# The gate projection of a hybrid encoder layer as Strassen products of half size

## The edit

Only the gates are computed in another way. The 1024 x 1024 activations `h` are seen as four quadrants a11, a12 (the first 512 tokens) and a21, a22 (the last 512), and each pair of gate chunks (1024 weight columns) as four quadrants b11 to b22 of 512 x 512. Strassen's scheme forms the four result quadrants from seven products m1 to m7 of 512 x 512 x 512, for each of three pairs; each product is 4 token tiles of 4 k-tiles x 3 matmuls. Five of the seven weight operands are sums of quadrants. Pool forms these sums in two instructions of 128 x 1024, ScalarE rounds them and VectorE forms the rest, one product ahead. The five sums of activation quadrants are formed once: Pool sums the lo parts, VectorE the hi parts and then both, ScalarE rounds, VectorE forms the rest. Results are joined in SBUF tiles `c11`, `c22` and `c_21_12`: ScalarE copies m1, m2 and m3 there, VectorE adds the others, ScalarE applies the sigmoid in SBUF, and SyncE sends them. Weight quadrants arrive as loads of 1 MB into the tiles `B`. `rope` is now called twice in a row behind the blocks, with a row tile for each; the keys are loaded in the last pair, and `prepare` runs at the last but one product.

```diff
-    NCHUNK, NROW = 7, 8 + 8 * 7
+    NROW, NPAIR = 16, 3
...
+    VA_SLOTS = (3, 4, 5, 1)
...
+    KINDS = ("m1", "m2", "m6", "m4", "m3", "m7", "m5")
+    NPROD = 7 * NPAIR
+    SUM_OF = {"m1": ("b11", "b22", ALU.add), "m6": ("b11", "b12", ALU.add), "m4": ("b21", "b11", ALU.subtract),
+              "m3": ("b12", "b22", ALU.subtract), "m7": ("b21", "b22", ALU.add)}
+    PLAIN = {"m2": "b11", "m5": "b22"}
+    SUMMED_W = [k for k in KINDS if k in SUM_OF]
...
+    TOP_SLOTS, LOW_SLOTS = ((0, 2), (1, 3)), ((6, 7), (4, 5))
...
+        B = {n: zone(nc, at[n], at[n] + 8)("gate_" + n, [P, 4, 512]) for n in at}
+        c11, c22, c_21_12 = [zone(nc, a, a + 8)(n, [P, 4, 512]) for n, a in (("c11", 120), ("c22", 128), ("c_21_12", 136))]
...
+        SIDE_OF = {"s1": ("a11", "a22", ALU.add), "s2": ("a21", "a22", ALU.add), "s6": ("a21", "a11", ALU.subtract),
+                   "s7": ("a12", "a22", ALU.subtract), "s5": ("a11", "a12", ALU.add)}
+        LEFT = {"m1": side["s1"], "m2": side["s2"], "m6": side["s6"], "m4": (x_hi("a22"), x_lo("a22")),
+                "m3": (x_hi("a11"), x_lo("a11")), "m7": side["s7"], "m5": side["s5"]}
...
+        def set_bank(n, t):
+            group = ((SS, PB[2]), (PB[0], PB[1]))[n % 2]
+            return group[t // 2][:, halves[t % 2]]
...
+                def load_b(name, p):
+                    r, c = {"b11": (0, 0), "b12": (0, 1), "b21": (1, 0), "b22": (1, 1)}[name]
+                    if p > 0 and name == "b22":
+                        sp.wait_ge(S["w_lo"], NQ + 14 * p)
+                    elif p > 0:
+                        sp.wait_ge(G["w_sum"], since(w_sums(p - 1, {"b11": "m4", "b12": "m3", "b21": "m7"}[name])))
+                    at = COL_GATE + 512 * (2 * p + c)
+                    sp.dma_start(B[name][:], w_v[:, 4 * r:4 * r + 4, at:at + 512]).then_inc(b_in[name][0], 16)
...
+                def side_low(i):
+                    n = SIDES[i]
+                    a, b, op = SIDE_OF[n]
+                    if n == "s1":
+                        pool.wait_ge(S["t"], nth(SUMMED, NB))
+                        pool.wait_ge(S["rk"], 16 * B_HEADS)
+                    elif n == "s2":
+                        for j in range(2):
+                            pool.wait_ge(st_out[j], 16 * (8 + sum(STORES[kinds[c]] for c in range(NB)
+                                                                  if kinds[c] in STAGED and stage_at(c) == j)))
+                    elif n == "s6":
+                        pool.wait_ge(S["rt"], 2)
+                    elif n == "s7":
+                        pool.wait_ge(S["row"], NROW)
+                        pool.wait_ge(G["x_sum"], since(6))
+                    else:
+                        pool.wait_ge(S["row"], NROW)
+                    nc.gpsimd.tensor_tensor(side_f[n][1], x_lo(a).bitcast(F32), x_lo(b).bitcast(F32), op)\
+                      .then_inc(G["x_low"], 1)
+                def weight_sum(n):
+                    p, kind = prod(n)
+                    a, b, op = SUM_OF[kind]
+                    for name in (a, b):
+                        pool.wait_ge(b_in[name][0], b_in[name][1] + 16 * (p + 1))
+                    if n < 2:
+                        pool.wait_ge(S["row"], T if n == 0 else NROW)
+                    else:
+                        pool.wait_ge(G["prod"], since(4 * (n - 1)))
+                    for g in range(2):
+                        at = slice(2 * g, 2 * g + 2)
+                        nc.gpsimd.tensor_tensor(WL_f[:, LOW_SLOTS[n % 2][g], :].rearrange("p (k n) -> p k n", k=2),
+                                                B[a][:, at, :], B[b][:, at, :], op).then_inc(G["w_sum"], 1)
...
+                side_low(0)
+                weight_sum(0)
+                side_low(1)
+                side_low(2)
...
+                side_low(3)
+                weight_sum(2)
+                side_low(4)
+                for n in range(3, NPROD):
+                    if prod(n)[1] in SUM_OF:
+                        weight_sum(n)
...
+                def side_hi(i):
+                    top, low = side[SIDES[i]][0], side_f[SIDES[i]][1]
+                    act.wait_ge(G["x_sum"], since(2 * i + 2))
+                    nc.scalar.activation(top, low, ACT.Copy).then_inc(G["x_top"], 1)
+                def weight_hi(n):
+                    p, kind = prod(n)
+                    if kind in PLAIN:
+                        sem, base = b_in[PLAIN[kind]]
+                        act.wait_ge(sem, base + 16 * (p + 1))
+                        if n == 1:
+                            act.wait_ge(S["row"], NROW)
+                        else:
+                            act.wait_ge(G["prod"], since(4 * (n - 1)))
+                    for g in range(2):
+                        if kind in PLAIN:
+                            src = B[PLAIN[kind]][:, 2 * g:2 * g + 2, :]
+                        else:
+                            act.wait_ge(G["w_sum"], since(w_sums(p, kind) - 1 + g))
+                            src = WL_f[:, LOW_SLOTS[n % 2][g], :].rearrange("p (k n) -> p k n", k=2)
+                        nc.scalar.activation(WL[:, TOP_SLOTS[n % 2][g], :].rearrange("p (k n) -> p k n", k=2), src, ACT.Copy).then_inc(S["w_hi"], 1)
+                def keep(n):
+                    p, kind = prod(n)
+                    dst, sem, count = {"m1": (c11, 0, 4 * p), "m2": (c_21_12, 2, 8 * p), "m3": (c_21_12, 2, 8 * p + 4)}[kind]
+                    act.wait_ge(sent[sem], sent_rows[sem] + 16 * count)
+                    for t in range(4):
+                        act.wait_ge(G["prod"], since(4 * n + t + 1))
+                        nc.scalar.activation(dst[:, t, :], set_bank(n, t), ACT.Copy).then_inc(G["copied"], 1)
+                def gate(p, kind):
+                    for t in range(4):
+                        for i, c in enumerate({"m4": (c_21_12,), "m3": (c22,), "m5": (c11, c_21_12)}[kind]):
+                            act.wait_ge(G["added"], since(added(p, kind, t, i + 1)))
+                            nc.scalar.activation(c[:, t, :], c[:, t, :], ACT.Sigmoid).then_inc(G["shaped"], 1)
...
-                    if c == 1:
-                        nc.scalar.preload_act_table(ACT.Sigmoid)
-                    for m in range(T):
-                        evac(8 + T * c + m)
-                        if m < 4 and c + 1 < NCHUNK:
-                            w_hi(at_unit[4 * c + 4 + m])
-                        if c == 1 and m == 4:
-                            rope_hi(0)
-                        if c == 2 and m == 1:
-                            rope_hi(1)
+                for i in range(8, NROW):
+                    evac(i)
+                    if i in (8, 9):
+                        rope_hi(i - 8)
+                    elif i in (10, 12, 13):
+                        side_hi({10: 0, 12: 1, 13: 2}[i])
+                    elif i == 11:
+                        weight_hi(0)
+                nc.scalar.preload_act_table(ACT.Sigmoid)
+                for n in range(NPROD + 1):
+                    before = prod(n - 1) if n > 0 else (0, "")
+                    if before[1] in COPIES:
+                        keep(n - 1)
+                    if n + 1 < NPROD:
+                        weight_hi(n + 1)
+                    if n < 2:
+                        side_hi(3 + n)
+                    if before[1] in ("m4", "m3", "m5"):
+                        gate(*before)
...
+                def side_sum(i):
+                    n = SIDES[i]
+                    a, b, op = SIDE_OF[n]
+                    top, low = side_f[n]
+                    if n == "s1":
+                        dve.wait_ge(S["vturn"], 1)
+                        dve.wait_ge(S["sums"], nth(SUMMED, NB))
+                    elif n == "s2":
+                        dve.wait_ge(S["hi"], len(splits) + 2)
+                        for j in range(2):
+                            dve.wait_ge(st_out[j], 16 * (8 + sum(STORES[kinds[c]] for c in range(NB)
+                                                                 if kinds[c] in STAGED and stage_at(c) == j)))
+                    elif n in ("s7", "s5"):
+                        dve.wait_ge(S["row"], NROW)
+                    nc.vector.tensor_tensor(top, x_hi(a).bitcast(F32), x_hi(b).bitcast(F32), op).then_inc(G["x_sum"], 1)
+                    dve.wait_ge(G["x_sum"], since(2 * i + 1))
+                    dve.wait_ge(G["x_low"], since(i + 1))
+                    nc.vector.tensor_tensor(low, low, top, ALU.add).then_inc(G["x_sum"], 1)
+                def side_lo(i):
+                    top, low = side[SIDES[i]]
+                    dve.wait_ge(G["x_top"], since(i + 1))
+                    nc.vector.tensor_tensor(low, side_f[SIDES[i]][1], top.bitcast(F32), ALU.subtract).then_inc(G["x_done"], 1)
+                def weight_lo(n):
+                    kind = prod(n)[1]
+                    for g in range(2):
+                        top, low = TOP_SLOTS[n % 2][g], LOW_SLOTS[n % 2][g]
```

(86 more changed lines are left out.)

## The computation

```python
def hybrid_mixer(h, positions, layer_idx, w_in, ...):
    proj = h @ w_in                                   # (1024 x 1024) @ (1024 x 6048)
    qa, ka, va, cq, ckv, kr, qc, kc, vc, gates = jnp.split(proj, offsets, axis=-1)
    oa = diff_attention(qa, ka, va, ...)
    ob = latent_attention(cq, ckv, kr, ...)
    oc = window_gqa(qc, kc, vc, ...)
    g = jax.nn.sigmoid(gates).reshape(b, s, N_BRANCH, d)
    merged = g[:, :, 0] * (oa @ w_branch_a) + g[:, :, 1] * (ob @ w_branch_b) + g[:, :, 2] * (oc @ w_branch_c)
    return merged @ w_o
```

## The kernel as it stood

| what | value |
|---|---|
| median of 3 runs (lowest to highest) | 2068.76 us (2065.37 to 2072.22) |
| the profiled execution, its own time | 2064.91 us |
| its span in the profile | 2063.1 us |
| TensorE busy | 1941.3 us (94%) |
| VectorE busy | 1316.0 us (64%) |
| ScalarE busy | 1103.7 us (53%) |
| GpSimd (Pool) busy | 264.2 us (13%) |
| mean granted TensorE clock | 0.973 of full speed |

### Profiler output for the unedited kernel

One profiled execution on the slowest core, in us unless ns is written; L12 is line 12 of the kernel. 1 busy time (PEld: TensorE's weight loads), 2 busy tenths in 40 slices (PEclk: granted clock), 3 DMA queues, 4 the chain that ended last, 5 costly groups with the idle time before them and its releaser, 6 DMA issues. The chain is left out here.

```text
span 2063.1 us, 31663 instructions
## 1 busy us (share of the span) xinstructions
PE 1941.3 (94%) x10106; PEld 1637.9 (79%) x10106; DVE 1316.0 (64%) x1954; ACT 1103.7 (53%) x1626; POOL 264.2 (13%) x313
## 2 busy tenths in 40 slices
PE   7999999999999999899989899997199999999997
PEld 7877777888887888799989788876188888888885
DVE  4345554121001998687867634467889999999994
ACT  4355555221111888677767511110278888888884
POOL 3400002000000345200005000000111111111110
PEclk9999999999999999999999999998599999999998
DMA  5136568443522542111138333331699999999992
GB/s 164 38 105 166 152 189 250 133 136 124 217 84 65 149 137 76 59 32 39 42 104 267 128 112 129 120 107 57 256 340 391 403 389 402 391 400 395 398 395 81
DMA packets 211049, 393.22 MB, mean 191 GB/s; under 512 B 34680, under 2 KB 112760, under 8 KB 210304
## 3 DMA queue, kind: packets, MB, share of 16 engines
q1 hardware_dynamic: 206224, 374.98, 51.7%
q0 software_dynamic: 4752, 17.30, 3.3%
HBM read 317.21 MB, written 75.01 MB: 190 GB/s over the span
## 5 line engine op out<-in xcount | busy, mean ns | idle before, releaser
L2652 DVE TENSOR_TENSOR e_lo<-raw,e_hi 128x1024 fp32r<-128x1024 f32 x384 | 463.8, 1269 | 34.5 <-ACT e_hi L2606 32.6
L2606 ACT ACTIVATE e_hi<-raw 128x1024 fp32r<-128x1024 f32 x384 | 389.3, 1066 | 46.6 <-PE Gps L2544 17.4
L786 DVE TENSOR_TENSOR WL<-w_raw,WH 128x1024 fp32r<-128x1024 f32 (+1 forms) x52 | 62.0, 1194 | 236.6 <-ACT WH L576 236.6
L1027 PE MATMUL PB<-WL,hT_hi 128*128 128x512 f32 x448 | 174.3, 389 | 0.0
L1026 PE MATMUL PB<-WH,hT_hi 128*128 128x512 f32 x448 | 174.3, 389 | 0.0
L1028 PE MATMUL PB<-WH,hT_lo 128*128 128x512 f32 x448 | 174.3, 389 | 0.0
L671 ACT ACTIVATE p_out<-PB 128x512 f32<-128x512 f32 x64 | 38.3, 599 | 248.3 <-PE PB L1028 244.3
L958 PE MATMUL PB<-hT_hi,WH 128*128 128x512 f32 (+1 forms) x368 | 120.0, 386 | 1.8 <-DVE tv L840 1.8
L960 PE MATMUL PB<-hT_lo,WH 128*128 128x512 f32 (+1 forms) x368 | 112.2, 365 | 0.0
L962 PE MATMUL PB<-hT_hi,WL 128*128 128x512 f32 (+1 forms) x368 | 111.7, 364 | 0.0
L1514 PE MATMUL PS<-kb,q 96*128 96x512 f32 x384 | 105.5, 410 | 0.0
(11 more groups left out here) (341 smaller groups left out, 4441.9 us busy)
## 6 DMA issues: line engine op xcount, KB each, us to landing
raw<-in_w_exp_gate SPq DMA_DIRECT2D x128, 512.0 KB, 5.5
raw<-in_w_exp_up SPq DMA_DIRECT2D x128, 512.0 KB, 6.8
raw<-in_w_exp_down SPq DMA_DIRECT2D x128, 512.0 KB, 6.0
w_raw<-in_w_in SPq DMA_DIRECT2D x47, 512.0 KB, 4.9
s_sig<-p_out SPq DMA_DIRECT2D x48, 256.0 KB, 2.0
msig<-s_sig SPq DMA_DIRECT2D x48, 256.0 KB, 2.7
q<-s_qa SPq DMA_DIRECT2D x32, 256.0 KB, 4.3
q<-s_qc SPq DMA_DIRECT2D x32, 256.0 KB, 4.2
```

Source lines behind the costliest of these rows:

```text
L1027: nc.tensor.matmul(bank, top, WL[:, w, cols], start=False, stop=False)
L2606: nc.scalar.activation(e_hi[s % SPLIT][:], raw[(KT + SLOTS * j + s) % RAW][:], ACT.Copy).then_inc(S["w_hi"], 1)
L2652: nc.vector.tensor_tensor(e_lo[s % SPLIT][:], raw[at][:], e_hi[s % SPLIT][:].bitcast(F32), ALU.subtract)\
```

## Measured

Change in run time: +0.45%.

| | before | after |
|---|---|---|
| median, 8 runs each | 2067.94 us | 2077.63 us |
| lowest to highest | 2063.24 to 2072.22 | 2068.55 to 2081.54 |
| ratio to before, 95% interval | | 1.0045 (1.0032 to 1.0057) |
| span of the profiled execution | 2063.1 us | 2067.2 us |
| mean granted TensorE clock | 0.973 | 0.965 |

The kernel became slower by 9.7 us in the median. The profiled execution of the changed kernel (its own time 2068.97 us) is one of its two shortest, so its trace shows only 4.1 us of the loss; a second profile of the same kernel, further down, shows the longer kind.

A forecast was written before the change was run, and what follows sets the result against it. TensorE was taken to set the pace in the projection, with added work hidden beside the products. 2068.8 us, less 32.6 for fewer matmul groups, plus 5 for losses at the ends, gave 2041 us, between 2034 and 2055.

The forecast's parts named there:

- TensorE's saving: In the gates, 336 groups of three matmuls replace 384 at 0.680 us each, taking 32.6 us off the path.
- The step that failed: For a summed weight in the gates, Pool's 5.1 us, ScalarE's 1.1 and VectorE's 1.19 were added to 7.4 us.
- The rival: Pool and VectorE slow each other from SBUF; Pool's sum takes 5.5 us, 36 us over 15 products, 2077 us; slower: 0.03.
- a chain forecast at 7.4: Pool, ScalarE and VectorE in series form a summed weight in 7.4 us, hidden within a product's 10.9 us.
- The start: First gate pair: activation sums and the late load of b12 meet the first weight sums, losing about 3 us.
- The tail: Last product: two adds and two sigmoids lie between the last matmul and the attention, losing about 2 us.

## Review

### Why the prediction was wrong

The forecast was 2041 us, in a range of 2034 to 2055, with a chance of 0.93 for faster; the kernel takes 2077.6 us and is slower by 0.45%. The main cause is that Pool's sums and VectorE's instructions with two inputs in SBUF shut each other out, at the start of the gates, where VectorE had no time to spare. With Pool's sums replaced by work of about the same length that reads almost nothing from SBUF, and all else as in the changed kernel, it took 2048.6 us: 29.0 us came back, 23.1 of them by the start of the attention. The forecast had the attention 27.6 us earlier than before the change, and it came 3.4 us later, so 31 us of the 36.6 us between forecast and result lie in the projection.

- **TensorE's saving was right.** The forecast was that 336 groups of three matmuls in place of 384, at 0.680 us each, would save 32.6 us. TensorE's rate in the products is unchanged (708 matmuls in 160 us before and after), and with no reading sums on Pool and the stores of the vb rows issued first the attention started 20.6 us earlier than before, after 1.7 us of later rows, 4.8 us of waiting, about 3 us at the low clock and 2.7 us of a longer change of phase.
- **The step that failed: durations of single rows were added as if the two engines were free of each other.** A 128x1024 subtraction of VectorE was priced at 1.19 us, as it runs with Pool idle. Next to Pool's sums two of them took 6.8 us, and a 128x2048 sum 6.7 us in place of 2.29; Pool's two sums of 128x2048 took 10.9 us together where one alone took 4.6. Each waited for the other to end. Next to a power of 10.6 us on Pool VectorE's sum kept its 2.29 us. The Trainium skill, in "SBUF — State Buffer", section "Who interferes with whom", says that a VectorE instruction with two SBUF inputs contends with a GpSimd instruction that reads SBUF, but not with one that only writes it. The trace agrees: beside Pool's memsets VectorE's 128x2048 sum took 2.28 us, and the additions with one input in PSUM stayed at 0.68 us in all kernels. The power goes against the rule as it stands: it too reads its two inputs from SBUF, and did not slow VectorE.
- **The rival named this, but put it in the wrong place.** It said that Pool and VectorE would slow each other, that one of Pool's two instructions for a weight sum would take 5.5 us, and that this would cost 2.4 us in each of 15 products. Pool's instruction took 2.65 us on average, and in the second and third pair the cost was nothing: TensorE was busy for 160.00 us of 160 from 480 to 640 us, though VectorE's subtractions for summed weights took 1.77 us on average there. A product leaves 10.9 us for a chain forecast at 7.4, and the stretch fitted in. All that the projection lost came before 480 us. That the rival's time, 2077 us, is the measured one is luck: it was added up from a loss in every product.
- **The start was priced at 3 us and took 14.0 us of waiting, with more behind it.** The five activation sums (each three instructions of 2.3 us on VectorE, one on ScalarE and one on Pool), two calls of `rope` and the first weights share one stretch of about 80 us. VectorE was busy for 51 of 60 us there. With only the activation sums of Pool replaced the kernel took 2058.5 us, with only its weight sums replaced 2061.3, and the attention started 13.8 and 11.0 us earlier: both kinds did it.
- **A stop in the va rows was not foreseen.** SyncE issued the stores of the vb rows behind eight row loads and 2 MB of weights; TensorE stopped 9.3 us, and the va rows took 12.4 us longer. Pool had a part in this as well: with its sums replaced the stop was 5.5 us. Yet with the stores issued first, the attention started only 1.8 us earlier (667.3 us against 669.1), since the waits in the first pair grew from 14.0 to 24.0 us: the chain of VectorE and Pool ended last. That kernel's median was 2069.2 us, level with before (ratio 1.0013, 0.9998 to 1.0028); most of these 8 us under the changed kernel's 2077.6 do not come from the projection, and are open.
- **The stops cost more than their length.** TensorE was granted the full clock until the stop in the va rows, 0.74 of it during the 9 us of the stop, and 0.54 in the 6 us behind it, that is mostly the 1.2 GHz level of the two, though it was busy for all six. From 420 to 480 us, with the stops of the first pair, it was granted 0.89, before the change 1.00. The products took 247.9 us: 228.5 of work at full rate, 14.0 of waiting, and 5.4 that are neither, mostly work at the low clock.
- **The tail was foreseen about right**: 2 us forecast, 2.7 measured; as forecast, the last adds and sigmoids ended behind the last matmul, at 666.7 us, before the attention could start.
- **What stays open.** The two profiles of the changed kernel agree in the projection to 1 us, and differ by 9 us behind it: the third attention took 98.1 us in one and 105.7 in the other, at granted clocks of 0.98 and 0.90, and before the change 98.3. The median is with the longer kind. More than half of the 9.7 us of loss may lie there and in the first attention (149.3 us from its first scores to the first scores of the second attention before, 151.8 and 152.9 after). Whether the changed kernel gets the lower clock there more often, and why, was not settled.

### What to carry to other kernels

A sum moved to Pool leaves VectorE alone only beside VectorE instructions that don't need two SBUF inputs; before moving it, mark in the trace what VectorE does at that very time, and add the two engines' times where both read pairs from SBUF. Judge a pipeline by its filling and not by its steady state: here 3.5 us of forecast slack in each product hid all interference, while the setup of the first products had none. A stop of the bounding engine that is removed gives back little while another chain ends later, so look for that chain first.

### What the runs showed of the hardware

A power on Pool is slow and quiet: 128x64 elements took 10.6 us, 128x13 took 2.4 us, and VectorE's 128x2048 sum beside it kept its 2.29 us. But Pool is held up in its turn: its additions of 128x8 elements, 0.20 us alone, took 2.1 to 2.3 us beside VectorE's 128x2048 sums, about the length of one such sum. A power is held up likewise: 128x13 took 4.5 us where it started just after a 128x2048 subtraction of VectorE, which took 2.29 us. For sums the waiting goes both ways: VectorE's 128x1024 subtraction beside Pool's 128x2048 sum ended 1.1 us after that sum had ended, and Pool's next sum ended 4.5 us after the subtraction.
